# Decoder layer on 8 cores: delta heads overlapped and inverted in pairs of blocks, compression with high and low parts side by side, down-projection between the up-projection blocks

**Profiler page.** The page is one execution under the profiler, slowest core; times in us unless marked ns, Lnnn a source line. Parts: engine busy times, 40 slices in busy tenths (PEclk is TensorE's granted clock), DMA queues, the critical chain, the costliest instruction groups (busy, mean ns, idle before and its releaser), DMA issues. The chain is left out here.

```text
span 1214.7 us, 13607 instructions; the slowest of 8 cores (1206.4 to 1214.7 us)
## 1 busy us (share of the span) xinstructions
PE 1077.9 (89%) x5303; PEld 762.6 (63%) x5303; DVE 795.4 (65%) x1151; ACT 609.0 (50%) x897; POOL 17.4 (1%) x21
## 2 busy tenths in 40 slices
PE   5869898989989999999799966899989989898995
PEld 4458676777777778788677734555555555554552
DVE  4567757585757434324622144889989899899994
ACT  6254445353635323323312123877576676677883
POOL 0004000000000000000000000000000000000000
PEclk9969999999999999999899977999999999999998
DMA  9343213031222134223434174899999999999994
GB/s 263 126 115 120 86 54 104 36 104 40 100 70 73 67 114 138 73 102 139 145 121 184 70 254 162 273 342 340 329 349 340 338 330 328 340 318 333 338 337 127
DMA packets 35590, 231.50 MB, mean 191 GB/s; under 512 B 4911, under 2 KB 5167, under 8 KB 8389
## 3 DMA queue, kind: packets, MB, share of 16 engines
q1 hardware_dynamic: 35527, 230.64, 56.1%
HBM read 230.08 MB, written 2.07 MB: 191 GB/s over the span
## 5 line engine op out<-in xcount | busy, mean ns | idle before, releaser
L1554 DVE TENSOR_TENSOR far_lo<-ffn_raw,far_hi 128x1024 fp32r<-128x1024 f32 x296 | 339.5, 1218 | 28.7 <-ACT far_hi L1548 28.5
L1548 ACT ACTIVATE far_hi<-ffn_raw 128x1024 fp32r<-128x1024 f32 x296 | 288.5, 1045 | 10.8 <-DMA ffn_raw<-in_ffn 6.7
L1490 PE MATMUL bank<-far_hi,h_parts 128*66 128x512 f32 x704 | 228.8, 396 | 24.9 <-DVE far_lo L1554 24.9
L338 PE MATMUL bank<-h_hi,w_hi 128*128 128x512 f32 x512 | 214.5, 419 | 12.8 <-DVE w_lo L510 12.8
L295 DVE TENSOR_TENSOR w_lo<-w_raw,w_hi 128x512 fp32r<-128x512 f32 x208 | 136.5, 690 | 106.8 <-ACT w_hi L289 106.5
L338 PE MATMUL bank<-h_lo,w_hi 128*128 128x512 f32 x512 | 201.4, 393 | 0.0
L338 PE MATMUL bank<-h_hi,w_lo 128*128 128x512 f32 x512 | 201.0, 393 | 0.0
L289 ACT ACTIVATE w_hi<-w_raw 128x512 fp32r<-128x512 f32 x208 | 125.1, 626 | 128.0 <-PE bank L338 62.9
L1490 PEld LDWEIGHTS bank<-far_hi,h_parts 128*66 128x66 f32 x704 | 96.2, 137 | 97.7 <-DVE far_lo L1554 35.5
L1490 PE MATMUL bank<-far_lo,h_parts 128*66 128x512 f32 x352 | 138.5, 393 | 0.0
L338 PEld LDWEIGHTS bank<-h_hi,w_hi 128*128 128x128 f32 x512 | 97.5, 191 | 30.1 <-DVE w_lo L510 13.5
(11 more groups left out here) (292 smaller groups left out, 1255.4 us busy)
## 6 DMA issues: line engine op xcount, KB each, us to landing
ffn_raw<-in_ffn SPq DMA_DIRECT2D x148, 1024.0 KB, 10.2
w_raw<-in_weights SPq DMA_DIRECT2D x60, 1024.0 KB, 5.0
x_t<-in_x_t SPq DMA_DIRECT2D x3, 1024.0 KB, 14.0
w_raw<-in_weights SPq DMA_DIRECT2D x8, 256.0 KB, 13.2
bias_rows<-bias_row SPq DMA_DIRECT2D x10, 149.0 KB
bias_tab<-bias_rows SPq DMA_DIRECT2D x10, 132.0 KB
x_t<-in_x_t SPq DMA_DIRECT2D x2, 512.0 KB, 8.3
cst<-in_cst SPq DMA_DIRECT2D x1, 768.0 KB, 18.2
```

What stands on the lines that cost most here:

```text
L338: m = nc.tensor.matmul(PB[n % 2][:], a[:, s, c], b[:, k, :], start=(k == 0 and i == 0), stop=(k == KT - 1 and i == 2))
L1490: m = nc.tensor.matmul(acc[0:NQ, :], x, w, start=(k == 0 and i == 0), stop=(k == n - 1 and i == 2))
L1548: nc.scalar.activation(f_hi[:, q % FRING, :], far_half(q), ACT.Copy).then_inc(far_hi_done, 1)
L1554: nc.vector.tensor_tensor(f_lo[:, q % FRING, :], far_half(q), f_hi[:, q % FRING, :].bitcast(F32), ALU.subtract)\
```

**Timings so far.**

| what | value |
|---|---|
| time, median of 3 | 1216.21 us (1216.11 to 1255.24) |
| profiled execution, its own time | 1216.46 us |
| its span on the slowest core (core 6) | 1214.7 us; the 8 cores 1206.4 to 1214.7 us |
| TensorE, VectorE, ScalarE busy | 1077.9, 795.4, 609.0 us |
| HBM read | 230.08 MB, 191 GB/s over the span |
| the last step of a delta head (`mix`), first and sixth | start at 142.2 and 425.1 us: 56.6 us from head to head |
| output of the sparse heads stored in `mix` | 758.7 us |
| first split of a unit of the last stage | 760.5 us |
| issue of the loads of the last stage, first to last | 703.1 to 1166.1 us |

**Task.**

```python
D_MODEL, SEQ, HEAD_DIM, D_FF = 2048, 512, 128, 5632
# a delta head (6 of them), in chunks of 64 tokens
a_mat = jnp.einsum('bhnid,bhnjd->bhnij', k_beta, k) * decay * (1.0 - eye)
t_mat = lax.linalg.triangular_solve(eye + a_mat, eye_b, left_side=True, lower=True, unit_diagonal=True)
u, w = t_mat @ v_beta, t_mat @ (k_beta * exp(g))
def step(state, xs):
    v_new = u_c - w_c @ state
    o_c = (q_c * exp(g_c)) @ state + attn_c @ v_new
    state = state * exp(g_last) + (k_c * exp(g_last - g_c)).T @ v_new
# sparse attention (6 heads, 2 K/V groups): K and V compressed from blocks of 32 tokens
hmid = gelu(blocks.reshape(B, G, n_cmp, 32 * HEAD_DIM) @ cmp_w1[i])      # (4096, 256), i = K, V
k_cmp or v_cmp = hmid @ cmp_w2[i]
# every softmax item: logits + bias, row max, exp, sum, normalize, @ V
# the rest of the layer
x = x + mixed @ w_out
g, v = split(causal_dwconv(rmsnorm(x) @ ffn_up, ffn_conv))               # 2048 x 11264
x = x + (silu(g) * v) @ ffn_down                                         # 5632 x 2048
return rmsnorm(x)
```

**Patch.** Five things are changed together.

- Delta heads: in five of the six levels two blocks of 128 share one product. The 64 columns of the odd halves of two blocks are packed beside each other (`pack_odd`, on VectorE), so that a level has 2 + 2 + 2 products of 128 columns instead of 4 + 4 + 4. Of the 128 x 128 result only the two diagonal quarters count; ScalarE copies those. The front end of the next head (`front_pe`, `front_act`, `front_dve`: norms, decay, the matrix A) runs in steps between the state steps of this head. The reciprocal of a 512-wide row of norms becomes one of 4 columns, turned by TensorE. The plan's fills are larger and the order of the units in a head is changed.
- Compression: the blocks and the weights are split in high and low parts; high and low of the blocks stand side by side in one 124-column operand, so that two products give three.
- Attention: three logit buffers instead of two, and the scores of item i + 2 come before the turning of item i.
- Last stage: the down-projection of pair e - 1 comes behind the up-projection of pair e, accumulating in four banks over the whole stage. Two of these banks take x1 at the start and three products for a step in place of two. Three more slots, used once, hold the first units.
- End: the last unit is loaded in four parts, and the finish of each bank is taken as the bank ends.

```diff
-COST_KV, COST_OWN, COST_MLP = 0.655, 0.33, 0.435
+FAR_ONCE = 3
+COST_KV, COST_OWN, COST_MLP = 0.655, 0.33, 0.23
...
-        s += [("kv", 2 * h), ("kv", 2 * h + 1), ("own", 2 * h), ("own", 2 * h + 1)]
+        s += [("kv", 2 * h)] + ([("own", 2 * h), ("kv", 2 * h + 1)] if h else [("kv", 1), ("own", 0)]) + [("own", 2 * h + 1)]
...
-DN_FILLS = ((("norm", 4.0), ("kk", 2.0), ("at", 1.3)) + tuple((f"{s}{lv}", 0.3) for lv in range(NL) for s in "yd")
-            + (("v0", 0.3), ("s0", 0.3), ("k1", 0.3), ("v1", 0.3), ("s1", 0.3), ("k2", 0.3), ("v2", 0.3), ("s2", 0.3),
-               ("k3", 0.3), ("v3", 0.3)))
+FRONT_FILLS = (("grow", 1.3), ("norm", 1.3), ("row", 1.3), ("kk", 1.3), ("at", 1.3))
+LEVEL_FILLS = tuple((f"{s}{lv}", 0.6) for lv in range(NL) for s in "yd")
+STATE_FILLS = tuple((s, 1.0) for s in "v0 s0 k1 v1 s1 k2 v2 s2 k3 v3".split())
+K_AHEAD = 10
...
-        limit = after(("own", 2 * h + 3))
-        for name, us in DN_FILLS:
+        last = after(("own", 2 * h + 3))
+        limit = last + K_AHEAD if h < DN_H - 1 else last
+        for name, us in LEVEL_FILLS + STATE_FILLS:
             spend(("dn", h, name), us, limit)
         until(("dn", h, "rest"), limit)
...
-                m = nc.tensor.matmul(mlp_bank(i), cb[:, i, l, :], raw[:, u % RAW, k * PAIR:(k + 1) * PAIR],
-                                     start=(l == 0), stop=(l == CMP_LEN - 1))
-                if k == OWN_STEPS - 1:
...
+                i, l = n // 4, n % 4 * OWN_STEPS + k
+                j = n // 2
+                if k == 0 and n % 2 == 0:
+                    pe.wait_ge(cb_hi, j + 1)
+                    pe.wait_ge(cb_v, 3 * (j + 1))
+                if l == 0:
+                    pe.wait_ge(dil_o, DIL_H)
+                    pe.wait_ge(att_m, DIL_H)
+                c = slice(k % 2 * PAIR, (k % 2 + 1) * PAIR)
+                both = (mlp_bank(i), cb_hl[:, j % 2, l % CMP_STRIDE, :], w_hi[:, s, c])
+                high = (mlp_bank(i)[0:NC2, :], cb_hl[:, j % 2, l % CMP_STRIDE, 0:NC2], w_lo[:, s, c])
+                for x, (o, a, b) in enumerate((both, high) if l == 0 else (high, both)):
+                    m = nc.tensor.matmul(o, a, b, start=(l == 0 and x == 0), stop=(l == CMP_LEN - 1 and x == 1))
+            elif kind == "kv":
                 c = slice(k % 4 * P, (k % 4 + 1) * P)
                 for i, (a, b) in enumerate(((w_hi, h_hi), (w_lo, h_hi), (w_hi, h_lo))):
                     m = nc.tensor.matmul(PB[n % 2][:], a[:, s, c], b[:, k, :],
...
+        far_once = [nc.alloc_sbuf_tensor_at("far_once0", [P, UNIT], F32, offset=tab_at)]
+
+        FAR_FIRST = ["once0", "raw0", "raw1", "raw2", "once1", "once2", "raw3"] + [f"h{i}" for i in range(FAR - RAW)]
+        FAR_RING = [p for p in FAR_FIRST if not p.startswith("once")]
+
+        def far_place(f):
+
+            return FAR_FIRST[f] if f < len(FAR_FIRST) else FAR_RING[(f - len(FAR_FIRST)) % FAR]
...
+                yield
+
+            def levels_pe(pe, h):
+                k = kT[h % 2]
                 for lv in range(NL):
                     pe.wait_ge(t_v, NL * h + lv + 1)
-                    if lv == 0:
-                        pe.wait_ge(vb_v, h + 1)
-                    for c in blocks():
-                        m = nc.tensor.transpose(W[3][:, c], B["T"][:, c], ident)
-                    m.then_inc(tt_ps, 1)
+                    if lv == NL - 1:
+                        for c in blocks():
+                            m = nc.tensor.transpose(W[3][:, c], B["T"][:, c], ident)
+                        m.then_inc(tt_ps, 1)
                     pe.wait_ge(lt_v, NL * h + lv + 1)
                     if lv == 0:
                         pe.wait_ge(at_a, h + 1)
-                    for c, d in zip(blocks(), halves()):
-                        m = nc.tensor.matmul(W[0][:, d], LT[:, lv % 2, c], part(B["T"][:, c], lv, 0), start=True, stop=True)
+                        pe.wait_ge(decay_a, 4 * h + 4)
+                    if lv < NL - 1:
+                        for c, d in pairs():
+                            m = nc.tensor.matmul(W[0][:, d], LT[:, lv, d], part(B["T"][:, c], lv, 0), start=True, stop=True)
+                    else:
+                        for c, d in zip(blocks(), halves()):
+                            m = nc.tensor.matmul(W[0][:, d], LL[:, c], part(B["T"][:, c], lv, 0), start=True, stop=True)
                     m.then_inc(y_ps, 1)
-                    if lv == 2:
-
+                    if lv < NL - 1:
+                        pe.wait_ge(to_v, (NL - 1) * h + lv + 1)
+                        for _, d in pairs():
+                            m = nc.tensor.transpose(W[3][:, d], TO[:, d], ident)
+                        m.then_inc(tt_ps, 1)
+                    if lv == 0:
+                        if h:
+                            pe.wait_ge(vn_a, TB * h)
+                        for c in blocks():
+                            m = nc.tensor.transpose(W[1][:, c], k[:, c], ident)
+                        m.then_inc(tr_ps, 1)
+                    if lv == 5:
                         pe.wait_ge(sqr_q, h + 1)
                         pe.wait_ge(*((o_v, h) if h else (r_done, 3)))
                         nc.tensor.matmul(QN, ones, sqq[:], start=True, stop=True).then_inc(normq_ps, 1)
+                    if lv == 4:
+                        pe.wait_ge(silu_a, 2 * h + 2)
+                        pe.wait_ge(kdec_a, TB * (h + 1))
+                        for c in blocks():
+                            m = nc.tensor.transpose(W[1][:, c], B["vp"][:, c], ident)
+                        m.then_inc(tr_ps, 1)
                     fill(pe, ("dn", h, f"y{lv}"))
                     pe.wait_ge(u_a, NL * h + lv + 1)
-                    pe.wait_ge(y_a, NL * h + lv + 1)
-                    for c, d in zip(blocks(), halves()):
-                        if lv < NL - 1:
-                            m = nc.tensor.matmul(W[2][:, d], B["U"][:, c], YC[:, d], start=True, stop=True)
-                        else:
+                    pe.wait_ge(y_a, y_count(h, lv))
+                    if lv < NL - 1:
+                        for _, d in pairs():
+                            m = nc.tensor.matmul(W[2][:, d], UO[:, d], YB[:, d], start=True, stop=True)
+                    else:
+                        for c, d in zip(blocks(), halves()):
                             m = nc.tensor.matmul(W[3][0:P // 2, d], YC[:, d], part(B["U"][:, c], lv, 1), start=True, stop=True)
                     m.then_inc(d_ps, 1)
-                    if lv == NL - 2:
-                        pe.wait_ge(qT_v, h + 1)
-                        nc.tensor.matmul(QK, B["kT"][:, LAST_C], qT[:], start=True, stop=True).then_inc(qk_ps, 1)
                     fill(pe, ("dn", h, f"d{lv}"))
-
-
+                    if lv == 0:
+                        turn_own(pe, h)
+
...
+                        if i == 1:
+                            pe.wait_ge(qT_v, h + 1)
+                            nc.tensor.matmul(QK, k[:, LAST_C], qT[:], start=True, stop=True).then_inc(qk_ps, 1)
                         fill(pe, ("dn", h, f"k{i}"))
                         pe.wait_ge(rb_v, 3 * h + i)
                     new = rb[:] if i else B["vb"][:, c[0]]
                     nc.tensor.matmul(W[1][:, c[i]], B["U"][:, c[i]], new, start=True, stop=True).then_inc(v_ps, 1)
+                    next(front, None)
                     fill(pe, ("dn", h, f"v{i}"))
                     pe.wait_ge(vn_a, TB * h + i + 1)
                     if i < TB - 1:
                         nc.tensor.matmul(W[2][:, c[i]], B["kdec"][:, c[i]], vn[:, i, :], start=True, stop=True)\
                             .then_inc(s_ps, 1)
+                        if i == 0:
+                            next(front, None)
                         fill(pe, ("dn", h, f"s{i}"))
...
-                        nc.scalar.activation(part(B["U"][:], lv, 1), part(W[3][:], lv, 1), ACT.Copy).then_inc(u_a, 1)
+                    if lv < NL - 1:
+                        act.wait_ge(y_ps, NL * h + lv + 1)
+                        for r in (slice(0, P // 2), slice(P // 2, P)):
+                            nc.scalar.activation(paired(YB[r, :])[:, :, r], paired(W[0][r, 0:SEQ // 2])[:, :, r], ACT.Copy)\
+                                .then_inc(y_a, 1)
+                        act.wait_ge(tt_ps, NL * h + lv + 1)
+                        nc.scalar.activation(UO[:], W[3][:, 0:SEQ // 2], ACT.Copy).then_inc(u_a, 1)
                     else:
+                        act.wait_ge(tt_ps, NL * h + lv + 1)
                         nc.scalar.activation(B["U"][:], W[3][:], ACT.Copy).then_inc(u_a, 1)
...
+            def pack_odd(dve, h, lv):
+
+                dve.wait_ge(t_v, NL * h + lv + 1)
+                if lv == 0:
+                    dve.wait_ge(decay_a, 4 * h + 4)
+                nc.vector.tensor_copy(packed(TO[:], lv), part(B["T"][:], lv, 1)).then_inc(to_v, 1)
+
+            def level_mask(lv):
+                b = LEVELS[lv]
```

(150 more changed lines are left out.)

783 lines of the change are left out of this document (441 added, 342 removed).

**Outcome.** Faster: a run takes 5.1% less time than it did.

The kernel takes 1153.88 us (median of four, 1150.31 to 1155.05) against 1216.16 us before: ratio 0.9485, 95% interval 0.9458 to 0.9512. The profiled execution took 1155.05 us, its span on the slowest core (core 1) 1153.3 us.

A forecast was written before the change was run, and what follows sets the result against it. TensorE's instruction stream was taken to bound the first 760 us, the weight stream the rest. Savings of 45 + 13 + 5 + 20 + 8 = 91 us gave 1125 us; the forecast was 1127 us, range 1100 to 1160.

The forecast's parts named there:

- a sum of 91 us saved: Whole kernel: delta heads 45, compression 13, logit buffers 5, MLP stage 20 and finish 8 us, giving 1125 us.
- Delta heads, 45 us forecast: Six delta heads: from 56.6 to 48 to 49 us a head, 45 us in all (six times 7.5).
- terms of 4 to 5 and some 4 us a head: Delta heads: paired level products save 4 to 5 us; overlapped front end and wider-spread projections remove some 4 us.
- Compression and softmax, 13 and 5 us forecast: Compression products from 28.5 to 15 us by high and low parts, minus 13; three logit buffers, minus 5 us.
- Last stage, 20 us and 8 us at the end forecast: MLP stage: interleaving evens the weight queue, minus 20 us; the 18 us finish after the last transfer loses 8.
- The forecast queue bound: Interleaved MLP stage: queue runs evenly at 338 GB/s, 3.1 us a unit; 133 units take 413 us plus a few.
- the 88 extra products of the down-projection fit under the queue: MLP stage: 88 more TensorE products, 20 us, were to be hidden under the weight queue.
- The stated way to end slower: Level chain outgrows TensorE's work, 62 us a head; third product holds MLP stage at 436 us: 1230 us; slower 0.02.

**Why the prediction was right in direction and range, and wrong on the last stage.**

The forecast was 1127 us (range 1100 to 1160), a sum of 91 us saved; 1153.88 us and 62 us were measured. **The main cause of the outcome: the six delta heads brought 58 us and the attention behind them 29.5 us, and the interleaved last stage gave 26 us back, some 17 of them because its in-order engines let the split weight pieces run out in each period.** With the last stage of before put back, cores with an undisturbed clock took 450.2 to 451.6 us for it, against 467.4 to 468.8 us on the same chip with the interleaved one: some 17 us are the stage itself. It loses them where ScalarE waits in place for g, the gated activations, and no piece is split meanwhile: with ScalarE and VectorE taking one more piece ahead of that work the stage took 446.9 to 450.4 us. The rest of the 26 us was seen on cores that had a TensorE clock of 0.81 for a part of each period. That the total fell into the range is luck in part: the stages ahead gave 24 us more than forecast, and the last one 54 us less.

- **Delta heads, 45 us forecast, 57.9 measured.** Right that TensorE was near full there and that fewer issues, less standing and a whole clock shorten a head (TensorE stood 5.6 of 60 us before, 3.0 after; clock 0.97 and 1.00). The terms were badly sized. Its own terms of 4 to 5 and some 4 us a head make 8 to 9, and the sum took 7.5. Halving the level products was put at 4 to 5 us a head; with them issued twice again a head took 2.4 us more. The front end taken along and the larger fills, put at some 4 us with the gaps, were worth 1.5 us when undone. The forecast left out the reciprocal: a 128x512 one of 3.35 us stood on the chain between two heads and became one of four columns. Put back on top of the rest it cost 3.2 us a head.
- **Where the 13.2 us a head are.** From the first to the sixth head's store a head went from 56.6 to 43.4 us. The parts that were undone account for 7.1 us of it. Another 2.3 us are no gain but work moved ahead of the first store: between the two stores the changed kernel issues 144 and 74 projection products of each of the three kinds, and the kernel before 158 and 80. With 0.227 us from one 512-wide product to the next and 0.12 us for a 256-wide one that is some 11.7 us over five heads (an estimate from the traces), and the first store comes 8.2 us later. For 3.8 us the cause stays open; the order of the convolutions and of the units was not run alone. The clock is no candidate: with all four parts undone it was 0.94 to 0.98 from 155 to 335 us, depending on the core, and 0.97 in the kernel before.
- **Compression and softmax, 13 and 5 us forecast, 29.5 measured.** The products of the compression went, with the projections among them, from 62 us (629.4 to 691.5) to 54 us (565.9 to 619.5): 8 us, not 13. Without some 33.5 us of projections in either (148 and 147 products) that is 28.5 and 20 us, where the forecast had 28.5 and 15. Ahead of it, from the sixth head's store, 5.6 us were saved that the forecast did not have. The stretch behind it, nearly all softmax items, went from 67 to 52 us: 15 us where the forecast had 5. In these two windows TensorE is busy 47.2 and 41.0 us at a clock of 0.77 and 0.93, and it waits 16.4 and 7.1 us for VectorE's rows of logits. So a part is less waiting and a part is clock; the three buffers and the new order of scores were not run apart. The two windows, before and after (busy us of TensorE, of its weight loads, VectorE, ScalarE and GpSimd, then clock, DMA share and GB/s):

```profile
692.00:759.00 67.00, 47.16 (x194) 29.76 (x194) 27.60 (x61) 17.97 (x43) 0.00 (x0) 0.77 0.54 188
620.00:672.00 52.00, 40.98 (x206) 27.58 (x205) 28.88 (x64) 19.21 (x45) 0.00 (x0) 0.93 0.83 283
```

- **Last stage, 20 us and 8 us at the end forecast, 26 us lost.** This is the step that failed. It said that interleaved blocks let the queue run evenly at 338 GB/s and that the stage then ends with the queue. The queue did run at 337 to 339 GB/s from 800 to 1100 us. But the stage ends when the last unit is computed. The order before drew its reserve of 12 units down at the end, at 2.2 us a unit in the down blocks. The interleaved order computes at 3.14 us a unit throughout, as fast as the queue brings them, so the reserve is full at the end, and 48 us of computing follow on the last transfers. The forecast took computing for faster than the queue without looking at what the new order does to the in-order engines. By the old blocks' own times 12 units would need 34.4 us; they took 37.7 us (36.6 on a core without 0.81).
- **What slowed it.** ScalarE waits 4 us in a period for g, TensorE then stands 2.2 us, and runs some 3 us at half clock behind it. The wait alone is not it, as ScalarE waited 4.4 us for each g in the kernel before too, and TensorE's stands were of at most 1.4 us. With ScalarE and VectorE taking one more piece first, the same instructions needed 32.9 us a period at first instead of 37.7, the clock was 1.00 from 800 to 900 us, and the undisturbed cores took 446.9 to 450.4 us for the stage, 20 us less. The forecast queue bound shows only in that run, as ScalarE waiting for transfers. Even so its stage took 450.4 us (core 2) and not the 426 that the forecast comes to: the queue brought only 210 GB/s from 672 to 700 us, and 23 us of computing followed the last transfers. That the queue starts slowly because the first slots to come free are those used once is read from the code and was not run.
- **The clock of 0.81.** The forecast had nothing on it. All eight cores of the changed kernel had stretches of it in the last stage, of 14 to 15 us each on the cores whose stage took 472.6 to 480.0 us. Four later runs with the same last stage on another chip had a stage of 467.2 to 469.0 us on every core. So up to 12 us of the slowest core's 480.0 go with this clock. What brings it on is not shown.
- **That the 88 extra products of the down-projection fit under the queue** was right in effect: without them the undisturbed cores took 1142.4 to 1145.5 us, no less than with them (1142.6 to 1146.3), their last stage took 3 to 8 us more, and TensorE stood 3.9 us in a period.
- **The stated way to end slower** was heads of 62 us, because the chain outgrows TensorE's work, and a last stage that stays at 436 us without its finish. The heads took 43.4 us. The last stage did worse than stay: 482 us with its finish, against 456 before.

**What to carry to other kernels.**

Before interleaving two phases of unlike pace, see where the reserve of prefetched tiles is spent: a slow phase that fills it and a fast phase that drains it took 17 us less here than an even pace equal to the queue's. When phases are woven together, look in each in-order engine for a wait placed before work that others need; letting ScalarE and VectorE do one more independent piece first was worth 20 us here, while removing 88 products was worth nothing. On a chain between serial steps, look at the longest single instruction first: a reciprocal of 3.35 us cost 3.2 us a head with the other parts undone, and the second half of the level products 2.4. And when steps are measured from one store to another, count the work between the stores: 2.3 of 13.2 us a head had only been moved ahead of the first one.

**What the runs showed of the hardware.**

The granted clock of TensorE had three values in these rows: 1.00 (2.4 GHz), 0.50 (1.2 GHz) for some 3 us behind a stand of 2.2 us, and 0.81 while it was working. In the kernel before, stands of up to 1.4 us in the up blocks left it at 1.00. The length of a stand alone does not decide: with the long reciprocal put back, TensorE stood 3.6 us on core 0 (253.2 to 256.8 us) and had 1.00 behind it.

The 0.81 differed by pairs of cores. From 800 to 900 us of the changed kernel cores 0 to 3 had a mean clock of 0.87 to 0.89, cores 4 and 5 0.91, and cores 6 and 7 0.94. In the run with the old last stage cores 2 and 3 had 0.81 from 700 to 760 us, and cores 0 and 1 had 1.00. Earlier in the changed kernel, from 450 to 510 us, all eight cores had 1.00 with TensorE busy all of the 60 us. The Trainium skill, page "TensorE: Matmul & The Clock Gate", section "Seeing it yourself", tells of a peak-current limit that takes a whole die to 13/16 of the clock, which is 0.8125, and holds it while the load lasts. The 0.81 of these rows agrees with that number. The rest does not fit here: cores 0 to 3 are one die, and two of them had 0.81 while the other two had 1.00; and the stretches of the changed kernel ended after 3 to 15 us with TensorE still working. That the limit is what acted is not shown by any run.
